# Query projection of a product-key expert layer: one accumulation over whole weight rows instead of head by head

## The chip, the cores and the metric

The kernel runs on one core of a Trainium2 chip, with one launch. The metric is the device time of that core in microseconds, from start to end of one execution. Alongside TensorE (PE), VectorE (DVE), ScalarE (ACT), GpSimd (POOL) and SyncE (SP) there are sixteen DMA engines. SyncE issues the plain transfers on one queue, GpSimd issues the gathers of experts on another, and both queues share the sixteen DMA engines.

## The reference

One step of a decoder layer for 1024 prompt tokens and 8 x 4 sampled tokens: conditioned norm, a combined projection, forgetting attention and a convolution module side by side, a projection back, a second norm, and then a layer of single-neuron experts (PEER) which is where the change lies. Cut to that layer:

```python
q = (hb @ w_query).reshape(128, 8, 2, 128)            # 1024 x 2048 weights: 8 heads, 2 halves, 128 wide
s = jnp.einsum('nhpd,hpkd->nhpk', q, sub_keys)        # 128 keys per half
s1, i1 = lax.top_k(s[:, :, 0], 16)
s2, i2 = lax.top_k(s[:, :, 1], 16)
cand = s1[..., :, None] + s2[..., None, :]            # 16 x 16 candidates
top, sel = lax.top_k(cand.reshape(...), 16)           # 16 experts per head and token
g = jax.nn.softmax(top, axis=-1)
act = gelu(einsum('nd,nhkd->nhk', hb, expert_u[eidx]))
out = einsum('nhk,nhkd->nd', g * act, expert_v[eidx])
```

`hb` is the second norm of the block's tokens (h2), 128 x 1024. Each of the 128 (head, rank) pairs picks one expert per token, that is a row of 2048 floats (1024 of u, 1024 of v) out of 16384.

## The kernel before

A first part of the program (up to some 620 us) computes the conditioning, the combined projection and the sampled attention. The change is in `tail`, the second part. It works through nine token blocks: t = 0 to 7 are the 128-token blocks of the prompt, t = 8 (`NB`) holds the 32 sampled tokens. For each block every engine runs the same list of `STEPS` steps (`step(s, t, nk)`): attention (steps 0 to 15), the convolution's end and the projection back (`S_CONV`), the residual and the second norm (`S_X1`), the routing (`S_ROUTE`), and the gates (`S_GATE`). The order is written out by hand and is the same on all engines; semaphores count what is done.

Between the steps of block t the engines work off the 128 expert groups of block t - 1. `iterate` does this: after step s every engine runs `PLAN[s]` groups. A group is one (head, rank) pair: GpSimd gathers 128 rows of 8 KB into one of eight slots of `ring` (L1128), VectorE forms the 128 dot products with h2 (L1535), ScalarE makes the gate's diagonal (L1247 to L1257), TensorE adds the weighted rows into the banks YY (L1691). A slot is free again when TensorE's sums have read it. PLAN sums to 128. In block 0 there are no experts of an earlier block: `PLAN_0` puts the first 33 groups of block 0 itself behind its own first heads, and block 1 spreads the remaining 95 over its steps in the proportions of PLAN. After block 8's steps the 32 groups of the sampled rows run by themselves.

The routing of a block, steps `S_ROUTE` on, is this:

- At step S_ROUTE TensorE writes the fold of h2 (32 small products, L1655, into the banks TT and SS; for the sampled rows eight transposes, L1650). ScalarE copies it to `h2c` later: in block 0 at step S_ROUTE + 1, otherwise at the start of the next block (`fold_h2`, L1232 and L1234).
- The weights of the query projection come head by head: `load_wq` (L1013) loads 256 columns of all 1024 rows, 1024 runs of 1 KB, into one of three buffers `wq`; the third is shared with the attention's keys. SyncE issues load h + 3 when the products of head h are done (semaphore `qd_done`).
- For head h, at an even step, TensorE does 16 products (two halves, eight chunks of 128 rows; L1672) into the bank M0. ScalarE copies the two halves to `qh` (L1208; L1204 for the sampled rows). At the odd step TensorE forms the scores with the keys (L1664) into V0 and ScalarE copies them (L1214).
- Two steps behind, VectorE runs `shortlist` (the best 16 of each half, from L1305 on) and `choose` (the best 16 of 256 sums, L1323 to L1343). Behind the last head `write_indices` (L1359 to L1369) gives GpSimd the indices of the block's experts; `write_gates` (from L1375) makes the gates. In block 0 every head hands over its indices by itself.

A block ends on VectorE with the product of the sums and the gate (L1544). The next block's gathers need the indices and free slots. SyncE's order is written out too: `tail_io(t)` issues keys, the block input `xb` (L1063) and the eight query loads, then `prefetch(t + 1)`, then the store of the block before.

Of the kernel before, what the change touches and what calls it, by code (L numbers as in the profile page):

```python
# [23 lines left out]
P = 128  # L24
D = 1024
DC = D // P
# [5 lines left out]
H = 8  # L32
# [16 lines left out]
def some(n):  # L49

    return not isinstance(n, int) or n > 0
# [824 lines left out]
NK = 128  # L876
# [6 lines left out]
FOLD = 2  # L883
# [5 lines left out]
S_CONV = 2 * H  # L889
S_X1 = S_CONV + 12  # L890
S_ROUTE = S_X1 + 7
S_GATE = S_ROUTE + 4
STEPS = S_GATE + 2 * H
S_STATE = 4
S_KEEP = 6

PLAN = [2, 2, 2, 3] * 4 + [2, 1, 1, 1, 2, 2, 1, 1, 2, 2, 2, 2] + [2, 1, 1, 1, 1, 2, 2] + [4, 4] + [3, 3] * 7 + [4, 4] + [3, 2]

PLAN_0 = [0] * (S_GATE + 1) + [2] * 12 + [3] * 3
LOWEST = -3.0e38  # L900
# [13 lines left out]
def tail(nc, I, O, S, K):  # L914

    with ExitStack() as ctx:
# [3 lines left out]
        ring = sb("ring", [P, RING, 2 * D])  # L920
        w_o = sb("w_o", [P, DC, D])
        shared = sb("shared", [P, 2 * SEQ])
        wq = [sb(f"wq{i}", [P, DC, 2 * NK]) for i in range(2)] + [shared[:, :].rearrange("p (k n) -> p k n", k=DC)]
        subk = sb("subk", [P, H, 2, NK])
        V = sb("V", [P, NB, DA])
        kh = [shared[0:AUG, i * SEQ:(i + 1) * SEQ] for i in range(2)]
# [6 lines left out]
        fT = sb("fT", [P, DC, P])  # L933
# [66 lines left out]

        @block.sync
        def _(sp):
            wqv = I["w_query"].rearrange("(k p) n -> p k n", p=P)

            def load_wq(t, h):
                b = h % 3
                if h > 2:
                    sp.wait_ge(qd_done, H * t + h - 2)
                elif b == 2:
                    sp.wait_ge(s_done, H * min(t + 1, NB))  # L1010
                elif t:
                    sp.wait_ge(qd_done, H * t - 1 + b)
                sp.dma_start(wq[b][:, :, :], wqv[:, :, h * 2 * NK:(h + 1) * 2 * NK]).then_inc(wq_in[b], 16)  # L1013

            def load_k(t, h):
                n, nk = H * t + h, keys_of(t)
                if n >= 2:
                    sp.wait_ge(s_done, n - 1)
                sp.dma_start(kh[n % 2][:, 0:nk], S["kT"][:, h, 0:nk]).then_inc(k_in[n % 2], 16)

            def prefetch(t):
                nk = keys_of(t)
                if t:
                    sp.wait_ge(s_done, H * t)
                    sp.wait_ge(m_ready, H * t)
                    sp.wait_ge(conv_done, t)
                    sp.wait_ge(qd_done, H * t - 2)
                sp.dma_start(qTb[:, :, :], S["qT"][:, :, t * P:(t + 1) * P]).then_inc(q_in, 16)
                sp.dma_start(mask[:, 0:nk], S["mask"][:, SEQ - P - t * P:SEQ - P - t * P + nk]).then_inc(mask_in, 16)
                sp.dma_start(win[:, :, :], S["uT"][:, :, t * P:t * P + P + W - 1]).then_inc(win_in, 16)  # L1030
                load_k(t, 0)
                load_k(t, 1)

            def load_sampled():

                sp.wait_ge(pv_done, H * NB)
                sp.dma_start(state, I["state_conv"].rearrange("n w c -> (n w) c").rearrange("(g p) c -> p g c", g=2))\
                    .then_inc(smp_in, 16)
                sp.dma_start(ue[:, :, :, W - 1:], S["uTs"].rearrange("p c (n q) -> p c n q", n=NS)).then_inc(smp_in, 16)
                sp.wait_ge(qd_done, H * NB)  # L1040
                sp.dma_start(fT[:, 0:CC, 0:TS], S["attTs"]).then_inc(smp_in, 16)  # L1041
                sp.wait_ge(x1_ready, NB)
                sp.dma_start(gate[0][0:TS, :], S["gate_s"][0]).then_inc(smp_in, 16)


            rest = [(xb[:, :], I["x_prompt"][0:P, :]), (gate[0][:, :], S["gate"][0])]
            rest += [(w_o[:, k, :], I["w_o"][k * P:(k + 1) * P, :]) for k in range(DC)]
            rest += [(subk[:, :, :, :], I["subkT"]), (gate[1][:, :], S["gate"][1])]
            assert len(rest) == REST

            def tail_io(t):
                r = height(t)
                if t < NB:
                    for h in range(2, H):
                        load_k(t, h)
                        if t == 0:
                            for dst, src in rest[2 * (h - 2):2 * (h - 1)]:
                                sp.dma_start(dst, src).then_inc(rest_in, 16)
                else:
                    load_sampled()  # L1060
                if t:
                    sp.wait_ge(x1_kept, t)
                    sp.dma_start(xb[0:r, :], I["x_prompt"][t * P:(t + 1) * P, :] if t < NB else I["x_sample"])\  # L1063
                        .then_inc(x_in, 16)
                load_wq(t, 0)
                load_wq(t, 1)
                for h in range(2, H):
                    load_wq(t, h)
                if t < NB - 1:
                    prefetch(t + 1)  # L1070

            def store_y(e):
                sp.wait_ge(y_ready, e + 1)
                dst = O["y_sample"] if e == NB else O["y_prompt"][e * P:(e + 1) * P, :]
                sp.dma_start(dst, yb[0:height(e), :]).then_inc(y_out, 16)


            for dst, src in ((cw[:, :, :], I["conv_wT"]), (cv[:, :, :], I["conv_v"])):
                sp.dma_start(dst, src).then_inc(conv_in, 16)
            prefetch(0)  # L1080
            sp.dma_start(V[:, :, :], O["v_prompt"].rearrange("(b p) n -> p b n", p=P)).then_inc(V_in, 16)
            tail_io(0)
            for i in range(1, NB + 1):
                tail_io(i)
                store_y(i - 1)
            sp.dma_start(gate[1][0:TS, :], S["gate_s"][1]).then_inc(gate_in, 16)
            store_y(NB)
            sp.wait_ge(y_out, 16 * (NB + 1))
# [48 lines left out]
        def _(act):  # L1137
# [7 lines left out]
            def step(s, t, nk):  # L1145
                r = height(t)
# [45 lines left out]
                                           scale=sgT[:, 1, c, 0:1], bias=modT[:, 24 + c, 0:1])  # L1192
                    a.then_inc(fT_ready, 1)

                if s == S_ROUTE + 1:
                    if not some(t):
                        fold_h2(0)
                if S_ROUTE <= s < S_ROUTE + 2 * H and (s - S_ROUTE) % 2 == 0:
                    h = (s - S_ROUTE) // 2
                    act.wait_ge(qd_done, H * t + h + 1)  # L1200
                    made = M0[:, 0:2 * P].rearrange("p (g t) -> p g t", g=2)
                    if smp:

                        act.activation(qh[:, :, :].rearrange("p g (q t) -> p g q t", t=TS),  # L1204
                                       made[:, :, 0:TS].unsqueeze(2).to_broadcast([P, 2, P // TS, TS]),
                                       ACT.Copy).then_inc(qh_ready, 1)
                    else:
                        act.activation(qh[:, :, :], made, ACT.Copy).then_inc(qh_ready, 1)  # L1208
                if S_ROUTE <= s < S_ROUTE + 2 * H and (s - S_ROUTE) % 2:
                    h = (s - S_ROUTE) // 2  # L1210
                    act.wait_ge(sc_done, H * t + h + 1)
                    if some(t) or h:
                        act.wait_ge(sc_free, H * t + h)
                    act.activation(sc[:, :, :].rearrange("p g k -> p (g k)"), V0[:, 0:2 * NK],  # L1214
                                   ACT.Copy).then_inc(sc_ready, 1)
# [50 lines left out]
        def _(v):  # L1266
# [123 lines left out]
            def step(s, t, nk):  # L1390
# [84 lines left out]
                    v.tensor_scalar(Pm[0:r, :], xb[0:r, :], a[:, 4:5], None, ALU.mult).then_inc(xs_ready, 1)  # L1475
                if s == S_X1 + 6 and smp:
                    modulate(r)
                if S_ROUTE + 2 <= s < S_ROUTE + 2 + 2 * H:
                    (choose if (s - S_ROUTE) % 2 else shortlist)(t, (s - S_ROUTE - 2) // 2)

                if s == S_ROUTE + 1 + 2 * H and some(t):
                    write_indices(t)
                if S_GATE < s < S_GATE + 2 * H and (s - S_GATE) % 2 and not some(t):
                    h = (s - S_GATE) // 2
# [75 lines left out]
        def _(pe):  # L1560
# [18 lines left out]
            def step(s, t, nk):  # L1579
# [61 lines left out]
                if s == S_X1 + 5:  # L1641
# [1 line left out]
                    for c in range(DC):  # L1643
                        mm = pe.transpose(SS[:, c * P:c * P + r], Pm[0:r, c * P:(c + 1) * P], ident[0:r, 0:r])
                    mm.then_inc(x1T_done, 1)
                if s == S_ROUTE:
                    pe.wait_ge(fT_ready, t + 1)
                    if smp:
                        for c in range(DC):
                            mm = pe.transpose(TT[:, c * P:(c + 1) * P], fT[:, c, :], ident[:, :])  # L1650
# [4 lines left out]
                                    mm = pe.matmul(bank[copy * HALF:(copy + 1) * HALF, c * P:(c + 1) * P],  # L1655
                                                   fT[:, c, g * HALF:(g + 1) * HALF], ident[:, :], start=True, stop=True)
                    mm.then_inc(h2_done, 1)
                if S_ROUTE <= s < S_ROUTE + 2 * H and (s - S_ROUTE) % 2:
                    h = (s - S_ROUTE) // 2
                    pe.wait_ge(qh_ready, H * t + h + 1)  # L1660
                    if some(t) or h:
                        pe.wait_ge(sc_ready, H * t + h)
                    for g in range(2):
                        mm = pe.matmul(V0[:, g * NK:(g + 1) * NK], qh[:, g, :], subk[:, h, g, :], start=True, stop=True)  # L1664
                    mm.then_inc(sc_done, 1)
                if S_ROUTE <= s < S_ROUTE + 2 * H and (s - S_ROUTE) % 2 == 0:
                    h = (s - S_ROUTE) // 2
                    b = h % 3
                    pe.wait_ge(wq_in[b], 16 * ((2 if b == 2 else 3) * t + h // 3 + 1))
                    for g in range(2):  # L1670
                        for k in range(DC):
                            mm = pe.matmul(M0[:, g * P:g * P + r], wq[b][:, k, g * NK:(g + 1) * NK], fT[:, k, 0:r],  # L1672
                                           start=(k == 0), stop=(k == DC - 1))
                    mm.then_inc(qd_done, 1)

            def project_out(g, chunks, r):
# [125 lines left out]
```

## Time and profile before

| what | value |
|---|---|
| median of 3 runs | 3812.92 us (3812.56 to 3818.82) |
| the profiled execution's own time | 3811.95 us |
| its span, first to last instruction | 3810.0 us |
| TensorE, VectorE, ScalarE, GpSimd busy | 81%, 65%, 41%, 33% of the span |
| moved by DMA | 1291.72 MB, of it 1124.27 MB by the gathers' queue |
| query loads | 72 of 1024 KB each |

Busy times are of one execution. TensorE's records are modelled at their ends, so a busy TensorE may still be waiting on something; the DMA share is the mean busy share of the core's sixteen DMA engines and can read a little over 1. In a timeline each row gives the start and the length in microseconds, the engine, the line, the operation, the tile written and read, and in brackets the idle time before it with what ended it.

### The profile page before, as it was taken

The numbers are of one execution on the slowest core, as the hardware profiler recorded it, in microseconds if no ns is written. First come the engines' busy times: TensorE is split into PE (matmuls) and PEld (weight loads), VectorE is DVE, ScalarE is ACT, GpSimd is POOL, SyncE is SP. The second block draws the span as 40 slices with busy tenths as digits, with TensorE's granted clock in tenths as the row PEclk, the third lists the DMA queues.
The fourth block names the chain that finished last, engine by engine and source line by source line (L and its number), as shares of the span: only waits on it lengthen the run. The fifth ranks groups of instructions, "written<-read, shape, count | busy, mean of one in ns | idle before, by whom it ended". The sixth has DMA issues, their size and how long they took to land.

```text
span 3810.0 us, 44007 instructions
## 1 busy us (share of the span) xinstructions
PE 3081.3 (81%) x11576; PEld 1398.5 (37%) x11576; DVE 2461.8 (65%) x6391; ACT 1552.8 (41%) x4275; POOL 1267.0 (33%) x1139
## 2 busy tenths in 40 slices
PE   8999975578878886888788768887887788757887
PEld 2576632333433342334233423343343334312341
DVE  0232224588787587768766876687667766856785
ACT  0244311256345534542554345435543554334333
POOL 0000030134334433443434333434343334434443
PEclk9899986799999988998899889989998899889879
DMA  9511154589999999999999989999999999989998
GB/s 360 61 43 53 36 192 138 189 313 407 401 387 403 401 409 360 408 407 406 367 407 402 399 339 406 403 398 367 407 406 391 346 409 407 407 334 417 410 398 367
DMA packets 300854, 1291.72 MB, mean 339 GB/s; under 512 B 39382, under 2 KB 135526, under 8 KB 165284
## 3 DMA queue, kind: packets, MB, share of 16 engines
q0 software_dynamic: 156672, 1124.27, 73.5%
q1 hardware_dynamic: 143916, 164.51, 13.8%
q8 instruction: 92, 1.51, 0.2%
q14 instruction: 174, 1.43, 0.1%
HBM read 1271.34 MB, written 17.79 MB: 338 GB/s over the span
## 4 chain that ended last, share of the span: by engine, by line
DMA 28%; PE 22%; DVE 17%; issue 9%; ACT 6%; SPq 1%; POOL 0%; DVEq 0%; POOLq 0%; ACTq 0%
DMA ring<-experts_dram,idxc 28%; PE YY L1691 13%; DVE ring L1535 5%; PE M L1672 3%; PE TT L1678 3%; DVE yac L1282 2%; ACT gw L1249 1%; ACT dg L1257 1%; SPq L1041 1%; ACT L1247 1%; ACT ga L1247 1%; DVE eq L1338 1%; DVE eq L1341 1%; DVE sel L1343 1%; PE SS L1566 1%
## 5 line engine op out<-in xcount | busy, mean ns | idle before, releaser
L1691 PE MATMUL YY<-ring,dg 128*64 128x512 f32 (+1 forms) x4224 | 1802.4, 666 | 581.9 <-ACT dg L1257 561.1
L1128 POOL DMA_INDIRECT ring<-experts_dram,idxc x1056 | 1218.3, 1154 | 1830.1 <-PE YY L1691 1633.3
L1535 DVE CUSTOM_DVE_ANT_0 ring<-ring,h2c 128x1024 f32<-128x1024 f32 x1056 | 1271.7, 1225 | 594.1 <-DMA ring<-experts_dram,idxc 584.4
L1691 PEld LDWEIGHTS YY<-ring,dg 128*64 128x64 f32 (+1 forms) x4224 | 512.1, 147 | 1650.4 <-ACT dg L1257 920.1
L1247 ACT ACTIVATE ga<-act 128x1 f32<-128x1 f32 x1056 | 210.8, 200 | 968.9 <-DVE act L1535 965.9
L1257 ACT ACTIVATE dg<-fold,gw 128x64 f32<-128x64 f32 x1024 | 356.0, 348 | 50.7 <-ACT gw L1249 2.6
L1249 ACT ACTIVATE gw<-ga,gc 128x1 f32<-128x1 f32 x1056 | 311.0, 295 | 35.0 <-ACT ga L1247 1.0
L1282 DVE SCALAR_TENSOR_TENSOR yac<-win,cw,yac 128x128 f32<-128x128 f32 x960 | 262.7, 347 | 0.0
L1672 PEld LDWEIGHTS M<-fT,wq 128*128 128x128 f32 x1728 | 202.0, 196 | 49.7 <-issue 48.4
L1672 PE MATMUL M<-fT,wq 128*128 128x128 f32 (+1 forms) x1728 | 211.5, 282 | 0.4 <-DMA wq<-w_query_dram 0.4
L590 PE MATMUL A<-w_in,hT 128*128 128x512 f32 (+1 forms) x432 | 192.6, 606 | 5.4 <-ACT kTb L415 3.6
L1208 ACT ACTIVATE qh<-M 128x256 f32<-128x256 f32 x64 | 24.6, 384 | 360.2 <-PE M L1672 360.2
L702 POOL DMA_INDIRECT pages<-cache_dram,k_idx x32 | 30.2, 943 | 398.0 <-POOLq L207 388.6
L1678 PE MATMUL TT<-w_o,fT 128*128 128x512 f32 (+1 forms) x288 | 137.9, 624 | 8.2 <-DVE fT L1457 6.8
L572 PEld LDWEIGHTS A<-hT,w_in 128*128 128x128 f32 x1152 | 139.2, 202 | 4.2 <-issue 4.2
L572 PE MATMUL A<-hT,w_in 128*128 128x128 f32 (+1 forms) x1152 | 139.9, 284 | 0.0
L1247 ACT ACT_TABLE_LOAD x96 | 123.2, 1283 | 12.1 <-DVE act L1535 10.3
L590 PEld LDWEIGHTS A<-w_in,hT 128*128 128x128 f32 (+1 forms) x432 | 79.0, 185 | 112.3 <-issue 106.1
L1566 PE MATMUL SS<-shared,t_qT 66*128 66x512 f32 (+1 forms) x192 | 89.0, 576 | 26.3 <-ACT h2c L1234 17.4
L1575 PEld LDWEIGHTS V<-V,t_PT 128*128 128x128 f32 x656 | 79.7, 194 | 53.4 <-issue 46.2
L147 PE MATMUL A<-wa,cT 128*9 128x512 f32 x192 | 87.2, 609 | 10.8 <-DMA wa<-w_ada_dram 10.8
L1575 PE MATMUL V<-V,t_PT 128*128 128x64 f32 x656 | 88.9, 283 | 5.1 <-DMA V<-v_prompt_dram_out 4.8
(304 smaller groups left out, 2514.4 us busy)
## 6 DMA issues: line engine op xcount, KB each, us to landing
wq<-w_query_dram SPq DMA_DIRECT2D x54, 1024.0 KB, 31.2
wa<-w_ada_dram SPq DMA_DIRECT2D x12, 2048.0 KB, 10.3
shared<-w_query_dram SPq DMA_DIRECT2D x18, 1024.0 KB, 31.8
ring<-experts_dram,idxc POOLq DMA_INDIRECT x1056, 14.5
w_in<-w_in_dram SPq DMA_DIRECT2D x8, 772.0 KB, 11.8
shared<-kT_scratch SPq DMA_DIRECT2D x16, 264.0 KB
w_in<-w_in_dram SPq DMA_DIRECT2D x1, 4096.0 KB, 20.6
xb<-x_prompt_dram SPq DMA_DIRECT2D x8, 512.0 KB, 5.4
```

The source lines that it names most:

```text
L572: mm = pe.matmul(A[half][:, (j % CC) * P:(j % CC) * P + r], w_in[:, k, ZG + j * P:ZG + (j + 1) * P], h[:, k, 0:r], start=(k == 0), stop=(k ...
L590: mm = pe.matmul(A[2 + j][0:r, :], h[:, k, 0:r], w_in[:, k, j * DA:(j + 1) * DA], start=(k == 0), stop=(k == DC - 1))
L1128: pool.indirect_dma_start(ring[:, k % RING, :], None, I["experts"], bass.IndirectOffsetOnAxis(idxc[:, k:k + 1], 0)).then_inc(g_in[k % RING ...
L1247: act.activation(ga[:, a:a + 1], act8[:, a:a + 1], ACT.Gelu).then_inc(gelu_done, 1)
L1249: act.activation(gw[:, a:a + 1], ga[:, a:a + 1], ACT.Copy, scale=gc[:, k:k + 1]).then_inc(gelu_done, 1)
L1257: act.activation(dg[:, k % DG, :], fold2[:, :], ACT.Copy, scale=gw[:, a:a + 1]).then_inc(diag_done, 1)
L1282: own.step(v.scalar_tensor_tensor(out_of(c), rows_of(c, k), cw[:, c, k:k + 1], out_of(c), ALU.mult, ALU.add))
L1535: v.tensor_tensor_reduce(out=u, in0=u, in1=h2, scale=1.0, scalar=0.0, op0=ALU.mult, op1=ALU.add, accum_out=act8[:, k % RING:k % RING + 1]) ...
L1575: mm = pe.matmul(V0[:, h * HD:(h + 1) * HD], PTs[:, b * P:(b + 1) * P], V[:, b, h * HD:(h + 1) * HD], start=(b == 0), stop=(b == nk // P - 1))
L1672: mm = pe.matmul(M0[:, g * P:g * P + r], wq[b][:, k, g * NK:(g + 1) * NK], fT[:, k, 0:r], start=(k == 0), stop=(k == DC - 1))
L1678: mm = pe.matmul(TT[0:r, g * 512:(g + 1) * 512], fT[:, k, 0:r], w_o[:, k, g * 512:(g + 1) * 512], start=(k == 0), stop=(k == DC - 1), skip ...
L1691: mm = pe.matmul(YY[o, half * 512:(half + 1) * 512], dg[:, k % DG, 0:w], ring[:, k % RING, D + half * 512:D + (half + 1) * 512], start=(k ...
```

## The change

The loads take whole rows: load h brings rows 128 h to 128 h + 127 of the query weights, 128 runs of 8 KB. With 128 rows no head can be finished, so the projection takes eight new steps, S_ROUTE to S_ROUTE + 7. In each, TensorE multiplies one chunk into all sixteen query halves (16 products), which are accumulated side by side in the four banks of SS and TT. The heads follow from `S_HEAD` = S_ROUTE + 8 on, with two steps each: ScalarE's copy of a head's two halves out of SS or TT one step ahead, then TensorE's scores, ScalarE's copy, VectorE's shortlist and choice. As SS and TT are taken, the fold of h2 moves behind the heads (step S_HEAD + 15); in block 0 it stays ahead of the projection, and TensorE waits there until ScalarE has copied it out. STEPS grows from 55 to 62, and PLAN is written anew: 12 groups in the eight chunk steps, 48 in the sixteen steps of the heads, 3 behind; before it had 8, 42 and 13 over the routing's steps. The 65 groups ahead of the routing stay as they were.

```diff
-S_GATE = S_ROUTE + 4
+S_HEAD = S_ROUTE + DC
+S_GATE = S_HEAD + 3
-PLAN = [...] + [4, 4] + [3, 3] * 7 + [4, 4] + [3, 2]
+PLAN = [...] + [2, 1] * 4 + [0] + [3] * 16 + [2, 1]
 # SyncE
-                sp.dma_start(wq[b][:, :, :], wqv[:, :, h * 2 * NK:(h + 1) * 2 * NK]).then_inc(wq_in[b], 16)
+                sp.dma_start(wq[b][:, :], I["w_query"][h * P:(h + 1) * P, :]).then_inc(wq_in[b], 16)
 # ScalarE
-                if s == S_ROUTE + 1:
+                if s == S_ROUTE:
                     if not some(t):
                         fold_h2(0)
-                if S_ROUTE <= s < S_ROUTE + 2 * H and (s - S_ROUTE) % 2 == 0:
-                    h = (s - S_ROUTE) // 2
-                    act.wait_ge(qd_done, H * t + h + 1)
-                    made = M0[:, 0:2 * P].rearrange("p (g t) -> p g t", g=2)
+                if S_HEAD <= s + 1 < S_HEAD + 2 * H and (s + 1 - S_HEAD) % 2 == 0:
+                    h = (s + 1 - S_HEAD) // 2
+                    act.wait_ge(qd_done, DC * (t + 1))
+                    if some(t) or h:
+                        act.wait_ge(sc_done, H * t + h)
+                    made = (SS, TT)[h // 4][:, h % 4 * 2 * P:(h % 4 + 1) * 2 * P].rearrange("p (g t) -> p g t", g=2)
 # VectorE
-                if S_ROUTE + 2 <= s < S_ROUTE + 2 + 2 * H:
-                    (choose if (s - S_ROUTE) % 2 else shortlist)(t, (s - S_ROUTE - 2) // 2)
-                if s == S_ROUTE + 1 + 2 * H and some(t):
+                if S_HEAD + 1 <= s < S_HEAD + 1 + 2 * H:
+                    (shortlist if (s - S_HEAD) % 2 else choose)(t, (s - S_HEAD - 1) // 2)
+                if s == S_HEAD + 2 * H and some(t):
                     write_indices(t)
 # TensorE
-                if s == S_ROUTE:
+                if s == (S_HEAD + 2 * H - 1 if some(t) else S_ROUTE):
                     pe.wait_ge(fT_ready, t + 1)
+                    if some(t):
+                        pe.wait_ge(qh_ready, H * t + H)
                     ...
-                    for g in range(2):
-                        for k in range(DC):
-                            mm = pe.matmul(M0[:, g * P:g * P + r], wq[b][:, k, g * NK:(g + 1) * NK], fT[:, k, 0:r],
-                                           start=(k == 0), stop=(k == DC - 1))
+                if S_ROUTE <= s < S_ROUTE + DC:
+                    k = s - S_ROUTE
+                    b = k % 3
+                    if k == 0:
+                        pe.wait_ge(fT_ready, t + 1)
+                        if not some(t):
+                            pe.wait_ge(cur_ready, FOLD)
+                    pe.wait_ge(wq_in[b], 16 * ((2 if b == 2 else 3) * t + k // 3 + 1))
+                    for i in range(2 * H):
+                        mm = pe.matmul((SS, TT)[i // H][:, i % H * P:i % H * P + r], wq[b][:, i * NK:(i + 1) * NK], fT[:, k, 0:r],
+                                       start=(k == 0 and i % 4 == 0), stop=(k == DC - 1), skip_group_check=True)
                     mm.then_inc(qd_done, 1)
```

## Rows read from the trace of the kernel before

**Rows 1.** The page's chain that ended last, by engine.

```profile
DMA 28%; PE 22%; DVE 17%; issue 9%; ACT 6%; SPq 1%; POOL 0%; DVEq 0%; POOLq 0%; ACTq 0%
```

**Rows 2.** Busy time by stretch, block 3: stretch, length, engines, clock, DMA, GB/s.

```profile
1492.00:1674.00 182.00, 147.15 (x419) 51.22 (x420) 127.74 (x301) 106.08 (x268) 75.01 (x64) 0.93 1.00 398
...
1695.00:1821.00 126.00, 102.64 (x415) 51.22 (x415) 103.76 (x295) 38.88 (x140) 47.03 (x42) 0.88 1.02 403
```

**Rows 3.** The same view: PE, PEld, DVE, ACT, POOL; block 1's heads.

```profile
998.00:1096.00 98.00, 87.87 (x383) 44.88 (x381) 89.35 (x271) 30.61 (x112) 38.48 (x34) 0.97 1.02 396
```

**Rows 4.** DMA queues from 2440 to 2520 us, gathers and query loads.

```profile
DMA packets 7483, 32.94 MB, mean 412 GB/s; under 512 B 496, under 2 KB 3888, under 8 KB 3888
...
q1 hardware_dynamic: 3443, 3.47, 12.9%
```

**Rows 5.** DMA queues from 3740 to 3785 us, gathers alone.

```profile
DMA packets 2604, 18.98 MB, mean 422 GB/s; under 512 B 288, under 2 KB 288, under 8 KB 288
```

**Rows 6.** Timeline of TensorE, start of block 3's routing.

```profile
1673.79 0.43 PE L1655 MATMUL TT<-ident,fT 128*64 128x128 f32 x2
...
1679.13 3.84 PE L1672 MATMUL M<-fT,wq 128*128 128x128 f32 x32
1682.90 4.99 PE L1691 MATMUL YY<-ring,dg 128*64 128x512 f32 x16
...
1688.46 6.01 PE L1691 MATMUL YY<-ring,dg 128*64 128x512 f32 x16
...
1698.17 1.93 PE L1691 MATMUL YY<-ring,dg 128*64 128x512 f32 x4
```

**Rows 7.** Timeline of VectorE, first heads of block 3.

```profile
1695.16 0.48 DVE L1305 MAX8 best<-sc 128x8 f32<-128x128 f32 x2
...
1713.76 0.48 DVE L1305 MAX8 best<-sc 128x8 f32<-128x128 f32 x2
...
1720.86 1.23 DVE L1535 CUSTOM_DVE_ANT_0 ring<-ring,h2c 128x1024 f32<-128x1024 f32 x1 [1.51 <-DMA ring<-experts_dram,idxc]
...
1731.39 0.48 DVE L1305 MAX8 best<-sc 128x8 f32<-128x128 f32 x2
```

**Rows 8.** Timeline of block 0, its first head.

```profile
704.97 3.84 PE L1672 MATMUL M<-fT,wq 128*128 128x128 f32 x32
...
709.12 1.02 ACT L1232 ACTIVATE h2c<-TT 128x1024 f32<-128x1024 f32 x1
...
711.48 0.49 DVE L1305 MAX8 best<-sc 128x8 f32<-128x128 f32 x2 [16.54 <-ACT sc L1214]
```

**Rows 9.** Timeline of VectorE, end of block 3.

```profile
1839.47 0.98 DVE L1365 SCALAR_TENSOR_TENSOR idxn<-sel 64x64 int32<-64x64 f32 x4
...
1859.07 1.23 DVE L1544 TENSOR_TENSOR t_PT<-YY,gate 128x1024 f32<-128x1024 f32 x1 [2.96 <-PE YY L1691]
```

**Rows 10.** Timelines of block 1: TensorE's fold, VectorE's first shortlist and end.

```profile
981.55 0.43 PE L1655 MATMUL TT<-ident,fT 128*64 128x128 f32 x2
...
997.74 0.49 DVE L1305 MAX8 best<-sc 128x8 f32<-128x128 f32 x2 [4.06 <-ACT sc L1214]
...
1123.90 1.23 DVE L1544 TENSOR_TENSOR t_PT<-YY,gate 128x1024 f32<-128x1024 f32 x1 [3.03 <-PE YY L1691]
```

**Rows 11.** DMA issues at 1720 and 1551 us: KB each, us to landing.

```profile
shared<-w_query_dram SPq DMA_DIRECT2D x1, 1024.0 KB, 26.4
...
t_xb<-x_prompt_dram SPq DMA_DIRECT2D x1, 512.0 KB, 10.4
```

**Rows 12.** Timelines of block 8: TensorE's transposes, VectorE's first shortlist to end.

```profile
3547.68 1.97 PE L1650 MATMUL TT<-ident,fT 128*128 128x128 f32 x8
...
3565.12 0.48 DVE L1305 MAX8 best<-sc 128x8 f32<-128x128 f32 x2
...
3707.30 0.78 DVE L1502 COPY idxc<-idxn 32x32 int32<-32x32 int32 x4
...
3722.35 1.23 DVE L1544 TENSOR_TENSOR t_PT<-YY,gate 128x1024 f32<-128x1024 f32 x1 [3.02 <-PE YY L1691]
```

More of the change, by code:

```diff
@@ L895 @@
 S_KEEP = 6
-PLAN = [2, 2, 2, 3] * 4 + [2, 1, 1, 1, 2, 2, 1, 1, 2, 2, 2, 2] + [2, 1, 1, 1, 1, 2, 2] + [4, 4] + [3, 3] * 7 + [4, 4] + [3, 2]
+PLAN = [2, 2, 2, 3] * 4 + [2, 1, 1, 1, 2, 2, 1, 1, 2, 2, 2, 2] + [2, 1, 1, 1, 1, 2, 2] + [2, 1] * 4 + [0] + [3] * 16 + [2, 1]
 PLAN_0 = [0] * (S_GATE + 1) + [2] * 12 + [3] * 3
@@ L922, in tail @@
         shared = sb("shared", [P, 2 * SEQ])
-        wq = [sb(f"wq{i}", [P, DC, 2 * NK]) for i in range(2)] + [shared[:, :].rearrange("p (k n) -> p k n", k=DC)]
+        wq = [sb(f"wq{i}", [P, 2 * H * NK]) for i in range(2)] + [shared]
         subk = sb("subk", [P, H, 2, NK])
@@ L1002, in _ @@
         def _(sp):
-            wqv = I["w_query"].rearrange("(k p) n -> p k n", p=P)
             def load_wq(t, h):
@@ L1208, in step @@
                         act.activation(qh[:, :, :], made, ACT.Copy).then_inc(qh_ready, 1)
-                if S_ROUTE <= s < S_ROUTE + 2 * H and (s - S_ROUTE) % 2:
-                    h = (s - S_ROUTE) // 2
+                if S_HEAD <= s < S_HEAD + 2 * H and (s - S_HEAD) % 2 == 0:
+                    h = (s - S_HEAD) // 2
                     act.wait_ge(sc_done, H * t + h + 1)
@@ L1657, in step @@
                     mm.then_inc(h2_done, 1)
-                if S_ROUTE <= s < S_ROUTE + 2 * H and (s - S_ROUTE) % 2:
-                    h = (s - S_ROUTE) // 2
+                if S_HEAD <= s < S_HEAD + 2 * H and (s - S_HEAD) % 2 == 0:
+                    h = (s - S_HEAD) // 2
                     pe.wait_ge(qh_ready, H * t + h + 1)
@@ L1665, in step @@
                     mm.then_inc(sc_done, 1)
[L1666 to L1669, printed above, removed]
-                    for g in range(2):
-                        for k in range(DC):
-                            mm = pe.matmul(M0[:, g * P:g * P + r], wq[b][:, k, g * NK:(g + 1) * NK], fT[:, k, 0:r],
-                                           start=(k == 0), stop=(k == DC - 1))
+                if S_ROUTE <= s < S_ROUTE + DC:
[9 more added lines that the diff above has]
+                                       start=(k == 0 and i % 4 == 0), stop=(k == DC - 1), skip_group_check=True)
                     mm.then_inc(qd_done, 1)
```

## Prediction

> **What bounds the kernel now.** I read the chain of waits first, then busy time by stretch, the queues of a stretch with and without query loads, and last the orders of TensorE and VectorE around the routing. In the chain [rows 1] the reader should see that no engine owns the end: transfers hold 28%, TensorE 22%, VectorE 17%. So a stretch has to be asked for its own limit. In block 3 (attention of token block 3, experts of block 2, some 370 us) the stretch up to the routing and the stretch of the heads both run with DMA at 1.00 to 1.02 of full and 398 to 403 GB/s, while VectorE is busy 128 of 182 and 104 of 126 us [rows 2]. In block 1, where fewer expert groups are left, the heads' stretch has VectorE busy 89 of 98 us [rows 3]: there VectorE is as much the limit as the transfers. What small packets cost is the difference between two stretches: with query loads in it the core moves 32.94 MB in 80 us (412 GB/s), 3.47 MB of them from the query queue [rows 4]; with gathers alone 18.98 MB in 45 us, 422 GB/s [rows 5]. At 0.422 MB/us the other 29.47 MB take 69.9 us, so 3.47 MB took 10.1 us: 0.343 MB/us for packets of 1 KB.
>
> In the order of the engines the thing to see is when the first head reaches VectorE. In block 3 TensorE starts the routing (the fold of the norm) at 1673.79, and the first shortlist runs at 1695.16, 21.4 us later [rows 6, 7]. From there eight heads are worked off with fifty-five expert groups between them.
>
> **The change, part by part.**
>
> *Order of the projections.* Before, a head needs its own 16 products; after, the first head needs all 128, since each chunk of 128 rows adds to all sixteen halves. The number of products and weight loads stays. Sixteen take 3.84 us and the next work starts 3.77 us after they did [rows 6], so a pass is 8 x 3.77 = 30.2 us. Between the chunks the new plan puts 12 expert groups on TensorE. A group's sums cost 1.25 us when four stand back to back (4.99), 1.50 in the other run of four (6.01), 1.93 alone [rows 6]; I take 1.50, since TensorE will always have a chunk to run between them, and keep the ends. From the last chunk to the first shortlist, copy, score and copy: in block 0 the products end at 704.97 + 3.84 = 708.81, the shortlist starts at 711.48, and a copy of 1.02 us of the norm lay between [rows 8]: 1.65 us. From routing start to first shortlist is then 30.2 + 12 x 1.50 + 1.65 = 49.9 us against 21.4: **28.5 us later** per block. The moved fold is no longer in it.
>
> *What comes after the first shortlist.* VectorE's pace for one head with six groups is 1731.39 - 1713.76 = 17.63 us, 1.51 of it a wait for a gather [rows 7], so 16.1 us of its own work. After the change no query load competes there and six gathers take 6 x 1.049 MB / 0.422 = 14.9 us, so I expect 16.1: VectorE becomes the limit of this stretch. Eight heads with 48 groups take 128.8 us; the last three groups (3 x 1.15, taking the spacing from a dot of 1.23 that overlaps the next) stand behind the indices, so these are written after 125.4 us. Indices to the output product took 1859.07 - 1839.47 = 19.6 us before, with nine groups [rows 9]. After, six groups are left: 19.6 less 3.45, leaves 16.1; in it the last dots paid for gathers that come 2.5 us apart (1.049 MB / 0.422) where a dot takes 1.2, which a ring that is full after a stretch led by VectorE saves once or twice: 14.5, between 13 and 16. Sum 139.9, before 1859.07 - 1695.16 = 163.9 [rows 7, 9]: **24.0 us saved**. Net for each of blocks 2 to 7: 28.5 - 24.0 = +4.5, six times 27.0.
>
> *Block 1* has 95 of 128 groups left, so 9 stand in the pass: 30.2 + 13.5 + 1.65 = 45.3 against 997.74 - 981.55 = 16.2, so +29.1. Behind it, VectorE has 35 groups instead of 48 beside the heads (128.8 - 13 x 1.15 - 2 x 1.15) and 13.4 after the indices: 124.9 against 1123.90 - 997.74 = 126.2 [rows 10]. Net **+27.8**: nothing was waiting there for transfers that could be won back.
>
> *Block 0* has no groups in the routing. TensorE folds until 704.97, then must wait for two copies of 1.02 us [rows 8], because the sums now live in the banks the fold was written to. 704.97 + 2.0 + 30.2 + 1.65 = 738.8 against 711.48: **+27.3**, behind which nothing waits for anything else. The loads of chunks 3 to 7 are hidden: three chunks give 11.3 us, and the block input, with as few packets and gathers beside it, landed in 10.4 [rows 11]. If TensorE falls to its lower level in the 2 us wait, at most one chunk (3.8 us) is added.
>
> *Block 8* (sampled rows; the same products in the same time): 49.9 against 3565.12 - 3547.68 = 17.4, +32.5; behind it 139.9 plus 0.8 for the copies of indices against 3722.35 - 3565.12 = 157.2, -16.5 [rows 12]. Net **+16.0**.
>
> *The end.* The copies of indices that start the last 32 gathers stood 3722.35 - 3707.30 = 15.1 us ahead of the output product [rows 12], with five groups left; now three, some 10.5 us ahead: **+4.5**, for those gathers then run at the transfers' pace.
>
> *The loads.* Bytes stay, 1024 packets of 1 KB become 128 of 8 KB, the size that the gathers have. Three of eight loads of a block lie in the stretch before the routing that transfers set: 3.15 MB at 0.343 against 0.422 MB/us, 9.2 - 7.5 = 1.7 us, in eight blocks **-13.7**. The other five (2.9 us per block) now lie beside TensorE's pass and I count nothing; if transfers still set the pace, they are the gain of a rival below. The Trainium skill ("DMA: Bandwidth & Descriptors", Why small descriptors are slow) puts a fixed three cycles on each packet beside one cycle for 32 bytes. By that 1 KB is 35 cycles for 32 and 8 KB 259 for 256, 8% cheaper, where rows 4 and 5 say 19%; the term would be -5 and the sum 9 us higher. I go by the rows.
>
> *Loads in the pass.* They come three deep behind a pace of 3.77 + 1.5 x 1.5 = 6.0 us per chunk, so a load has 3 x 6.0 - 3.8 = 14 us. Loads of 1 KB packets took 26.4 us in the heads' stretch, the block input with as few packets as the new loads (128, of 4 KB) 10.4 [rows 11]. With packets twice that size I estimate 12 us: hidden, with little to spare. Queued behind a late one on TensorE are the sums of the groups, and so VectorE's ring.
>
> *At nothing:* the fold in its new place (some 5 us of TensorE while VectorE is in the last head's choice; TensorE loses 30 us of products in that stretch, so there is cover); its wait for the last head's copy, long done by then; the waits for a head's copy, in the same order as before; the prefetch of the next block, which SyncE sends after chunk 5, earlier among the groups than before, so nothing behind it on the queue is later.
>
> **Sum.** 27.3 + 27.8 + 27.0 + 16.0 + 4.5 - 13.7 = +88.9, on the execution's own 3811.95: 3901. The median shown is 1 us above that, no matter here.
>
> **Bounds.** Sums at 1.25 or 1.93: -23 or +40. A head's pace up to the 17.63 of rows 7: 1.5 x 7 in seven blocks, +73; below 16.1 nothing, it is instructions only. The five loads won as well: -23. A half-rate chunk in block 0: +4. From +43 to +206; for my case alone 3855 to 4000.
>
> **Rivals.**
> 1. *The ring hides the late first head.* Eight slots hold gathers that landed in the pass, and blocks 2 to 8 come out even; block 0 and 1, the end and the loads remain: 27.3 + 27.8 + 4.5 - 13.7 = +46, 3858. For it: DMA at 1.02 in the heads' stretch [rows 2], and my +4.5 is a small difference of large terms. Against: indices of the next block end a fixed order on VectorE, which no buffer shortens.
> 2. *Faster: the transfers set every end.* Then only the price of bytes counts, with all eight loads cheaper: 8.39 MB, 24.5 - 19.9 = 4.6 us, in eight blocks -37, and only block 0's 27.3 is paid: 3802. It decides from the point where, in block 1 too, each choice of a head still ends before its gather lands. Against: VectorE's 89 of 98 us [rows 3].
> 3. *The loads are late in the pass.* If 26.4 us to land [rows 11] holds, chunk 3 ends at 3.8 + 26.4 + 3.8 = 34, chunk 6 at 64, chunk 7 at 71 instead of 48: 23 us in each of blocks 1 to 8, +184 on mine: 4085. Against: the 10.4 us. The skill speaks against it too: by "DMA: Bandwidth & Descriptors", Queues, rings and completion order, an engine drains some 9 to 17 descriptors of one ring before it turns to another, and eight per engine would go in one turn; no run before shows it for 8 KB packets.
>
> **Numbers.** My case 0.60, rival 1 0.18, rival 3 0.10, rival 2 0.08, 0.04 for what I didn't think of. The likeliest time is 3901. 3830 to 4000 holds the first two and leaves out the other two. A difference under 0.2% (7.6 us) can't be told from none in this kernel. Slower 0.90 (my case, rivals 1 and 3, part of the rest), same 0.03, faster 0.07.
>
> **What would show it.** First shortlist of block 0 near 739, of block 1 some 29 us later after its fT than before; in blocks 2 to 7 some 50 us from the first product to the first shortlist, chunks 6 us apart and no wait of TensorE for query weights; then heads 16.1 us apart with hardly a wait for gathers and DMA below 1.0; query loads landing in 8 to 14 us. I am wrong if heads stay 17 us apart with DMA full (rival 2 or a larger loss), if block 1 costs under 15 us, or if chunks stand 10 us apart behind their loads.

## The result, and the profile after

The changed kernel takes 3902.66 us (median of 4, 3897.26 to 3918.28), the kernel before 3815.28 in the same comparison: a ratio of 1.0239 [1.0222, 1.0257], slower, where 3901 was forecast. The profiled execution of after took 3897.26 us, span 3895.3; against 3811.95 of before that is +85.3, for a forecast sum of +88.9.

The page of after, its chain of what ended last by engine, answers to [rows 1]:

```profile
DVE 28%; PE 24%; DMA 14%; issue 11%; ACT 6%; SPq 1%; POOL 1%; DVEq 0%; POOLq 0%; ACTq 0%
```

Transfers have lost half of their share of the chain (28 to 14%), and VectorE has taken it (17 to 28%). Where that happens is seen in block 3, taken apart into the stretch up to the routing, the pass over the eight chunks, the heads, and what is left up to the output product (busy time by stretch: stretch, length, PE, PEld, DVE, ACT, POOL, clock, DMA share, GB/s):

```profile
1548.00:1727.00 179.00, 148.08 (x415) 52.04 (x416) 127.99 (x300) 104.96 (x264) 74.95 (x62) 0.90 0.96 390
1727.00:1775.00 48.00, 47.84 (x312) 33.82 (x311) 14.81 (x24) 11.80 (x42) 15.14 (x15) 1.00 1.01 415
1775.00:1901.00 126.00, 86.83 (x280) 33.23 (x279) 114.09 (x331) 43.11 (x150) 51.60 (x45) 0.88 0.99 393
1901.00:1917.00 16.00, 10.70 (x28) 4.14 (x28) 12.17 (x27) 9.68 (x23) 9.78 (x9) 0.79 0.96 347
```

In the pass TensorE is busy 47.84 of 48 us and VectorE 14.81; for VectorE this is a long hole (before, the stretch from the fold to the first shortlist was 21 us long, from 1674 to 1695, with VectorE busy 9.67). In the heads' stretch VectorE is busy 114 of 126 us where it was 104 [rows 2], and DMA falls just under 1. TensorE's order in that pass (start, duration; of each chunk the products of the first eight halves are shown), answering to [rows 6]:

```profile
1729.62 2.05 PE L1678 MATMUL SS<-fT,wq 128*128 128x128 f32 x16
...
1735.26 2.05 PE L1678 MATMUL SS<-fT,wq 128*128 128x128 f32 x16
...
1740.89 2.05 PE L1678 MATMUL SS<-fT,shared 128*128 128x128 f32 x16
```

The chunks stand 5.64 us apart, with no wait for a load. VectorE in the same block: the residual add ahead of the routing, the first shortlist, the next, the indices and the output product, answering to [rows 7, 9]:

```profile
1705.32 1.23 DVE L1469 TENSOR_TENSOR t_xb<-t_xb,t_PT 128x1024 f32<-128x1024 f32 x1
...
1775.98 0.49 DVE L1306 MAX8 best<-sc 128x8 f32<-128x128 f32 x2 [7.09 <-ACT sc L1215]
...
1792.06 0.48 DVE L1306 MAX8 best<-sc 128x8 f32<-128x128 f32 x2
...
1900.92 0.97 DVE L1366 SCALAR_TENSOR_TENSOR idxn<-sel 64x64 int32<-64x64 f32 x4
...
1914.40 1.23 DVE L1545 TENSOR_TENSOR t_PT<-YY,gate 128x1024 f32<-128x1024 f32 x1 [3.06 <-PE YY L1697]
```

The heads are 16.1 us apart, where 17.63 was read before, and the output product follows the indices by 13.5 us. Loads land in a third of the time (page, DMA issues: count, KB, median us to landing; 31.2 and 31.8 before):

```profile
wq<-w_query_dram SPq DMA_DIRECT2D x54, 1024.0 KB, 9.6
...
shared<-w_query_dram SPq DMA_DIRECT2D x18, 1024.0 KB, 9.3
```

To follow every block I used one mark that the change doesn't touch, VectorE's residual add that makes x1 ahead of the routing (L1469, the first of these lines; L1468 in the kernel before, in block 3 at 1652.27), and took from the timelines A = from that add to the first shortlist, B = from there to the output product, C = from there to the next block's add:

| stretch | before, us | after, us | difference | forecast |
|---|---|---|---|---|
| block 0, A | 23.5 | 49.7 | +26.2 | +27.3 |
| block 1, A + B | 161.0 | 188.7 | +27.7 | +27.8 |
| blocks 2 to 7, A (mean) | 43.0 | 69.8 | +26.8 | +28.5 |
| blocks 2 to 7, B (mean) | 163.8 | 138.7 | -25.1 | -24.0 |
| block 8, A + B | 202.7 | 237.6 | +34.9 | +16.0 |
| C, blocks 2 to 8 (mean) | 165.0 | 162.4 | -2.6 | -1.7 |
| from block 8's output product to the last one, of the sampled rows | 82.7 | 85.9 | +3.2 | +4.5 |

Blocks 2 to 7 end +1.8, +2.3, +0.3, +1.2, -2.7 and +7.3 later by A + B, 10.2 in all; C is -18.3 over seven blocks. With block 0's later work (+4.3) and its earlier start (-2.7), neither of them in the forecast, the parts add up to +85.5. The total was right, but partly because two misses cancel: block 8 cost 19 us more than forecast, the middle blocks 17 less.

Block 8 is the surprise. TensorE's order there, the same groups of products with 32 columns:

```profile
3595.33 1.97 PE L1678 MATMUL SS<-fT,wq 128*128 128x32 f32 x16
...
3600.89 1.97 PE L1678 MATMUL SS<-fT,wq 128*128 128x32 f32 x16
...
3608.02 2.04 PE L1678 MATMUL SS<-fT,shared 128*128 128x32 f32 x16
...
3615.29 1.97 PE L1678 MATMUL SS<-fT,wq 128*128 128x32 f32 x16
...
3644.18 3.62 PE L1678 MATMUL SS<-fT,wq 128*128 128x32 f32 x16
...
3654.77 3.62 PE L1678 MATMUL SS<-fT,wq 128*128 128x32 f32 x16
```

and its busy time by stretch:

```profile
3595.40:3604.50 9.10, 9.10 (x72) 7.69 (x72) 4.23 (x8) 3.69 (x13) 3.00 (x4) 1.00 1.02 423
...
3606.00:3622.00 16.00, 16.00 (x78) 9.63 (x77) 4.80 (x9) 2.92 (x11) 2.81 (x3) 0.71 1.01 420
3622.00:3634.00 12.00, 12.00 (x44) 8.09 (x43) 3.36 (x6) 1.04 (x5) 0.94 (x1) 0.50 0.87 349
3634.00:3648.00 14.00, 14.00 (x54) 11.08 (x54) 0.00 (x0) 0.78 (x4) 2.81 (x3) 0.50 0.51 178
```

Chunks start 5.6 us apart at first, then 7.1 to 7.7, then 10.6: the granted clock is 1.00 at the start, and from the fifth chunk on it is 0.50, the 1.2 GHz level, though TensorE is recorded busy 14.0 of 14.0 us. Products that took 1.97 us take 3.62, the sums of the groups queue behind them, VectorE has nothing to do and DMA falls to 0.51. VectorE's first shortlist of the block has waited 36.68 us:

```profile
3667.03 0.49 DVE L1306 MAX8 best<-sc 128x8 f32<-128x128 f32 x2 [36.68 <-ACT sc L1215]
```

In the kernel before the same products also had 32 columns, but some six groups of sums stood between the products of one head and the next, where there are now one or two between chunks. There the clock went up and down (0.68 to 1.00 in stretches of 16 us) and came to 0.86, 0.84 and 0.79 in three stretches from the start of this block's routing to its last head.

### The profile page after: what moved, and what is told of

Its sections match the earlier page's. It is cut to its first block, busy times and chain, and to the rows that moved or that the text cites. A ratio compares the mean times of both kernels' runs of the same rounds, so it can differ in the third digit from the quotient of the medians.

```text
span 3895.3 us, 44095 instructions
## 1 busy us (share of the span) xinstructions
PE 3086.1 (79%) x11576; PEld 1414.7 (36%) x11576; DVE 2459.2 (63%) x6391; ACT 1563.9 (40%) x4275; POOL 1287.8 (33%) x1139
## 4 chain that ended last, share of the span: by engine, by line
DVE 28%; PE 24%; DMA 14%; issue 11%; ACT 6%; SPq 1%; POOL 1%; DVEq 0%; POOLq 0%; ACTq 0%
DMA ring<-experts_dram,idxc 14%; PE YY L1697 11%; DVE ring L1536 10%; PE SS L1678 4%; PE TT L1678 3%; PE TT L1684 3%; DVE yac L1283 2%; DVE eq L1339 1%; DVE eq L1342 1%; DVE sel L1344 1%; ACT L1248 1%; DVE eq L1311 1%; DVE bix L1310 1%; ACT gw L1250 1%; SPq L1040 1%
## 5 line engine op out<-in xcount | busy, mean ns | idle before, releaser
L1127 POOL DMA_INDIRECT ring<-experts_dram,idxc x1056 | 1241.8, 1176 | 1859.5 <-PE YY L1697 1604.3
L1678 PEld LDWEIGHTS SS<-fT,wq 128*128 128x128 f32 x864 | 105.4, 199 | 43.4 <-issue 43.4
L1306 DVE MAX8 best<-sc 128x8 f32<-128x128 f32 x144 | 34.8, 283 | 135.3 <-ACT sc L1215 135.3
L1678 PE MATMUL SS<-fT,wq 128*128 128x128 f32 (+1 forms) x864 | 114.6, 287 | 2.1 <-issue 2.1
L1678 PE MATMUL TT<-fT,wq 128*128 128x128 f32 (+1 forms) x864 | 110.7, 283 | 0.0
L1678 PEld LDWEIGHTS TT<-fT,wq 128*128 128x128 f32 x864 | 106.2, 200 | 0.0
```

What stands on the lines that cost most here:

```text
L1127: pool.indirect_dma_start(ring[:, k % RING, :], None, I["experts"], bass.IndirectOffsetOnAxis(idxc[:, k:k + 1], 0)).then_inc(g_in[k % RING ...
L1678: mm = pe.matmul((SS, TT)[i // H][:, i % H * P:i % H * P + r], wq[b][:, i * NK:(i + 1) * NK], fT[:, k, 0:r], start=(k == 0 and i % 4 == 0) ...
```

## The experiments

Each was timed beside the kernel before. Marks A, B and C are those of the table.

**1. Packets alone.** The kernel before in its old order, with the weights laid out per head on the host, so that a head's load is 128 packets of 8 KB:

```diff
-            wqv = I["w_query"].rearrange("(k p) n -> p k n", p=P)
+            wqv = I["w_query"]
...
-                sp.dma_start(wq[b][:, :, :], wqv[:, :, h * 2 * NK:(h + 1) * 2 * NK]).then_inc(wq_in[b], 16)
+                sp.dma_start(wq[b][:, :, :], wqv[h]).then_inc(wq_in[b], 16)
...
-        "w_o": g["w_o"][0], "w_query": g["peer_w_query"][0],
+        "w_o": g["w_o"][0], "w_query": g["peer_w_query"][0].reshape(DC, P, H, 2 * NK).transpose(2, 1, 0, 3),
```

> The order of the kernel before, head by head, with the query weights laid out by the host so that one head's 256 columns of a chunk's row stand together: each load is 128 packets of 8 KB. Same results as before. My theory (1 KB packets cost 0.343 against 0.422 MB/us, and the order is what loses time): the transfers set blocks 2 to 8 here, so a block gains up to 4.6 us, in all 25 to 37 us: 3778 to 3790. Rival (the small packets' extra busy share overlaps with the gathers and costs nothing): 3815, within 0.2%.

Measured 3788.48 against 3811.11, ratio 0.9944 [0.9928, 0.9961]: inside the expected range, though the gain is 22.6 us and not the 25 to 37 of the theory. A head's load landed in 9.5 us where it took 31.2:

```profile
wq<-w_query_dram SPq DMA_DIRECT2D x54, 1024.0 KB, 9.5
```

A barely moved (43 to 45 in blocks 2 to 7), B and C lost some 2.5 us each. The eight heads themselves did not become shorter (first to last shortlist 126.1 us before, 125.8 here, mean of blocks 2 to 7); what B lost lies behind them. So packets of 8 KB are worth some 23 us by themselves, and the rest of the change costs more than the total shows: 3903 - 3788 = 114 us at equal packets. In these 114 us are the order of the projections, block 8's fall of the clock (experiment 3) and the new PLAN, which was not run by itself.

**2. The new order with packets of 1 KB.** Each load of the changed kernel as two transfers of every other KB of a row:

```diff
-                sp.dma_start(wq[b][:, :], I["w_query"][h * P:(h + 1) * P, :]).then_inc(wq_in[b], 16)
+                for a in range(2):
+                    sp.dma_start(wq[b][:, :].rearrange("p (b a n) -> p a b n", a=2, n=256)[:, a],
+                                 I["w_query"][h * P:(h + 1) * P, :].rearrange("p (b a n) -> p a b n", a=2, n=256)[:, a])\
+                        .then_inc(wq_in[b], 16)
```

> The changed kernel, each load of whole rows sent as two transfers that take every other run of 1 KB: 1024 packets of 1 KB again, the same bytes in the same buffers. My theory: a load takes 20 to 30 us to land beside the gathers instead of 9.6, the chunks of the pass are paced by their loads (about 8 to 11 us instead of 5.6), TensorE waits for query weights, and blocks 1 to 8 lose 15 to 25 us each on top of 2 us of transfers: 4030 to 4110. Rival (ring and TensorE's other work hide the later loads): only the transfers' price, 3915 to 3940.

Measured 4011.29, ratio 1.0519 [1.0501, 1.0538]: a little under the range of the theory that it supports, and far above the rival's. The page's DMA issues of this run:

```profile
wq<-w_query_dram SPq DMA_DIRECT2D x108, 512.0 KB, 15.9
...
shared<-w_query_dram SPq DMA_DIRECT2D x36, 512.0 KB, 17.7
```

and TensorE's timeline in block 3's pass:

```profile
1783.69 3.73 PE L1681 MATMUL SS<-fT,wq 128*128 128x128 f32 x16 [13.56 <-DMA wq<-w_query_dram]
...
1812.34 3.79 PE L1681 MATMUL SS<-fT,wq 128*128 128x128 f32 x16 [4.35 <-DMA wq<-w_query_dram]
```

TensorE waits for the loads and restarts at the lower clock (3.7 instead of 2.05 us; granted clock 0.65 from 1783 to 1789 us). A rises to 84 to 92 in blocks 2 to 7; B stays at 138. The loss has another shape than expected: the chunks do not come at a slower pace throughout, but there is one wait of 11.6 to 13.6 us ahead of the fourth chunk in each of blocks 2 to 7, and in three of them one of 2.3 to 4.4 ahead of the eighth. Blocks 2 to 7 lose 15 to 21 us each in A, block 1 only 6 and block 8 only 2. This is my third rival, loads late in the pass, made real in part: the new order needs the whole rows, for without them it costs another 109 us, where the rival's price was 184.

**3. Block 8 with 128 columns.** The changed kernel, with the pass of the sampled block computed for all 128 columns (the further 96 are read by nobody):

```diff
-                        mm = pe.matmul((SS, TT)[i // H][:, i % H * P:i % H * P + r], wq[b][:, i * NK:(i + 1) * NK], fT[:, k, 0:r],
+                        mm = pe.matmul((SS, TT)[i // H][:, i % H * P:i % H * P + P], wq[b][:, i * NK:(i + 1) * NK], fT[:, k, 0:P],
```

> The changed kernel, but in block 8 the products of the pass take all 128 columns of the norm (the 32 sampled rows stand there four times) instead of 32; the results used are the same. Theory (block 8 lost 35 us because the 32-column products let TensorE fall to 1.2 GHz from the fourth chunk on): the granted clock stays at 1.0 in the pass, a chunk takes some 5.6 to 7 us throughout instead of 10.6, the pass some 48 instead of 70 us: 3876 to 3886. Rival (block 8 waits for its late query loads or for the end of the sampled work before it): 3903, unchanged.

Measured 3874.62, ratio 1.0168 [1.0151, 1.0185]; 28 us under the changed kernel, 1.4 us beyond the expected range. Four times the columns make the block faster. TensorE's busy time and clock (sixth figure) in that pass:

```profile
3598.00:3614.00 16.00, 16.00 (x105) 12.55 (x105) 6.17 (x10) 4.27 (x16) 4.44 (x4) 0.91 1.02 422
3614.00:3630.00 16.00, 16.00 (x111) 11.51 (x110) 4.94 (x8) 3.36 (x13) 4.19 (x4) 1.00 1.01 420
3630.00:3644.00 14.00, 14.00 (x94) 10.13 (x93) 1.23 (x2) 1.23 (x5) 3.80 (x5) 1.00 1.00 402
```

The first half of the first chunk still runs at the lower level (3.17 us where later ones take 2.05), behind an idle gap of 3.12 us and the sums of one group; then the clock reaches 1.00 and holds it, DMA stays full, and A of block 8 falls from 100.1 to 75.1 us. With B at 137.3, A + B is 212.4: +9.7 over the kernel before, for the forecast +16.0 and the +34.9 of the 32 columns.

**4. A shorter pass.** The second half of each head gets only the first chunk's product, so that 72 of 128 products are left:

```diff
-                    for i in range(2 * H):
+                    for i in range(0, 2 * H, 1 if k == 0 else 2):
```

> The changed kernel with part of the projection left out: of each head's two halves the second gets only the first chunk, so 72 products a block instead of 128, 13.2 us less in each pass; nothing else changes. My theory (the first head's lateness is the loss; in blocks 0, 1 and 8 it is on the path, in blocks 2 to 7 the transfers are as full as VectorE): blocks 0, 1 and 8 gain 13 us each, blocks 2 to 7 at most 4 each: 3840 to 3864. Rival A (the pass is on the path in every block): 9 x 13.2 = 119 us, 3784. Rival B (the ring hides the pass): 3903.

Measured 3860.02, ratio 1.0138 [1.0115, 1.016]: in the range, but not by the way I gave for it. Of 43 us less, 30 are block 8's (A 69.9; its clock over the pass is 0.87, with half as many of the 32-column products beside the same sums) and 6 block 1's, where 13 each were expected. Block 0 gained nothing and blocks 2 to 7 one to three us each in A, given back in B (mean 140.6 instead of 138.7). In block 0 the loads are why. TensorE's timeline in its pass:

```profile
713.95 1.16 PE L1678 MATMUL SS<-fT,wq 128*128 128x128 f32 x8 [1.38 <-DMA wq<-w_query_dram]
717.73 1.16 PE L1678 MATMUL SS<-fT,wq 128*128 128x128 f32 x8 [1.72 <-DMA wq<-w_query_dram]
...
728.26 2.08 PE L1678 MATMUL SS<-fT,wq 128*128 128x128 f32 x8 [3.38 <-DMA wq<-w_query_dram]
```

and the pass of block 3 as a stretch:

```profile
1718.00:1763.00 45.00, 39.12 (x200) 23.37 (x200) 15.28 (x26) 11.19 (x39) 15.69 (x15) 0.96 1.02 413
```

In block 3 DMA is at 1.02 and TensorE no longer full; it waits 2.0 us for a load and 3.8 us for the diagonals of groups (ScalarE's `dg`), in three waits. Twelve gathers and five loads of 1.05 MB at 0.422 MB/us [rows 5] are 42 us, an estimate of how short the pass can get, however few products it has. The whole pass of 48 us is only some 6 above this floor of its transfers. This experiment therefore can't say what TensorE's products alone cost in the middle blocks.

**5. The fold alone.** The kernel before, with the fold of the second norm moved behind the last head as in the changed kernel:

```diff
-                if s == S_ROUTE:
+                if s == (S_ROUTE + 2 * H - 1 if some(t) else S_ROUTE):
...
+                    if h == 0:
+                        pe.wait_ge(fT_ready, t + 1)
```

> One part of the change alone, on the kernel before: from block 1 on, the fold of the second norm stands behind the last head's scores instead of ahead of the first head's products; loads and order of the heads as before. My theory (in the old order the transfers set blocks 2 to 8): the first head comes 5 us earlier, block 1 gains at most 5, the others up to 1 each: 3803 to 3813, hardly to be told from 3811. Rival (the fold ahead of the routing was on the path in every block): 5 x 8 = 40 us, 3771.

Measured 3813.61 against 3812.83, ratio 1.0008 [0.9997, 1.0019]: no difference (0.6 us above the expected range, within the noise). In block 1 the first shortlist came 5 us sooner (A 34.8 to 29.6) and B took 6 us more (126.2 to 132.3). In the old order the fold is worth nothing in either place, as costed; in the new order only one place was run.

**6 and 7. A slower choice of heads in both orders.** The comparison that finds a head's winners (a one-hot of 128 x 512 elements) is run three times instead of once, in the changed kernel and in the kernel before; VectorE has some 1.5 us more per head, 11.7 per block:

```diff
+                for _ in range(3):
+                    own.do(v.tensor_tensor(eq[:, :, :, :], px[:, 1:3, :].unsqueeze(3).to_broadcast([P, 2, TOP, TOP]),
+                                           io16[:, :].unsqueeze(1).unsqueeze(1).to_broadcast([P, 2, TOP, TOP]),
+                                           ALU.is_equal))
```

> The changed kernel, with the comparison that builds the one-hot table in a head's choice done three times (the same values again): 1.46 us more VectorE per head, 11.7 per block. Theory (in the new order VectorE sets the heads' stretch in every block): nearly all nine blocks pay it, 4 x 11.7 to 9 x 11.7 with 2 to 7 paying at least 6 of it: 3975 to 4008. Rival (the transfers still set the heads' stretch in blocks 2 to 7): blocks 0, 1 and 8 alone pay, 3938.

> The same threefold comparison in the kernel before. Theory (there a head takes 18.0 us by the transfers and VectorE has 16.1 of work): blocks 0 and 1 pay 11.7 each, blocks 2 to 8 hide most of it: 3834 to 3860. Rival (VectorE sets the heads there as well): 9 x 11.7 = 105, 3916.

The changed kernel took 3989.68, ratio 1.0459 [1.0442, 1.0475], +87 on its own time; the kernel before 3842.51, ratio 1.0076 [1.0061, 1.0091], +30. In the new order each block pays nearly the whole 11.7 (B is 9 to 12 us longer in every block from 1 to 8; by the total, 87 / 11.7 = 7.4 blocks); the heads of block 3 (VectorE's shortlists) stand 17.4 us apart instead of 16.1:

```profile
1813.32 0.49 DVE L1306 MAX8 best<-sc 128x8 f32<-128x128 f32 x2 [4.77 <-ACT sc L1215]
...
1830.75 0.48 DVE L1306 MAX8 best<-sc 128x8 f32<-128x128 f32 x2
...
1848.02 0.48 DVE L1306 MAX8 best<-sc 128x8 f32<-128x128 f32 x2
```

In the old order blocks 2 to 7 went from 17.7 to 18.3 us a head to 18.1 to 18.7, and only blocks 0 and 1 paid much, 13 and 10 us. Where the rest went is seen in VectorE's waits for gathers in block 3's heads (us in total, times, longest): the kernel before from 1695 to 1821 us, then the same with the threefold comparison from 1716 to 1844 us:

```profile
DVE ring L1535 <- DMA ring<-experts_dram,idxc: 15.7, 12, 2.5
...
DVE ring L1536 <- DMA ring<-experts_dram,idxc: 7.4, 6, 1.7
```

The added work filled half of the time that VectorE had waited for transfers. In the changed kernel VectorE does not wait for a single gather in the heads of block 3, and at most 1.6 us in those of any other of blocks 1 to 8. So the heads' stretch is set by VectorE after, and by gathers that land late before.

**8. What can be kept.** Experiment 1, with the fold of experiment 5 and 128-column products in block 8:

```diff
-                            mm = pe.matmul(M0[:, g * P:g * P + r], wq[b][:, k, g * NK:(g + 1) * NK], fT[:, k, 0:r],
+                            mm = pe.matmul(M0[:, g * P:(g + 1) * P], wq[b][:, k, g * NK:(g + 1) * NK], fT[:, k, 0:P],
```

> The old order with the query weights laid out head by head (the first run of this study, 3788), plus the later fold, plus 128-column products in block 8. If the old order with 8 KB packets is held by transfers alone, 3780 to 3790; if the first head's time still counts there, 3760 to 3775.

Measured 3782.51, ratio 0.9926 [0.9912, 0.994], in the range for transfers alone: the fastest of all, 30 us under the kernel before in that comparison and some 120 under the changed one. Over experiment 1 (0.9944 [0.9928, 0.9961]) it shows no sure gain; the intervals overlap.

## Why the prediction was right, and where it was off

The time was right, and so, in blocks 0 to 7, was the mechanism that made it: the first head waits for all products, VectorE stands idle in the meantime, and what it has missed it can only partly win back. In block 8 the mechanism was another. By the steps:

- **Block 0 and block 1** came out as worked out (+26.2 for +27.3, +27.7 for +27.8). With fewer or no gathers to wait for, there was nothing to win back.
- **The order of the projections** in blocks 2 to 7: 46.4 us from first product to first shortlist for 49.9, in all six blocks alike and without a gap of TensorE between the products; the first product came some 2 us later after the residual add than the fold did before, so A grew by 26.8. The chunks came 5.64 us apart for 6.0; the sums of a group cost less beside a chunk than the 1.50 taken, the lower bound of 1.25. TensorE set this pass, but by experiment 4 its transfers stand close behind: with fewer products the pass hardly gets shorter. The prediction did not see this second limit.
- **The heads' pace** was 16.1 as said, and experiments 6 and 7 show VectorE as its cause. From the first shortlist to the output product 25.1 us were won back for 24.0: 13.4 between the first and the last shortlist (126.1 to 112.7) and 11.7 behind it (37.7 to 26.0), where fewer groups are left.
- **Net of the middle blocks**: +1.7 each instead of +4.5. Rival 1 is thus nearly true there, yet not by its mechanism, a ring that holds what landed: the old order lost some 2 us a head to gathers that landed late (18.0 for 16.1), which the new one does not, and this, with the groups that now run ahead of the last head instead of behind it, happens to nearly equal the later start. The difference of two large terms was rightly marked as weak.
- **Loads in the pass** were hidden: no wait of TensorE for them, 9.6 us for an estimate of 12. Experiment 2 shows how near the other case is: at 16 to 18 us for half a load more than half of rival 3's loss is there.
- **The packets** gave -2.6 us a block in C where -1.7 was taken from [rows 4, 5]; experiment 1, with the packets alone, gave -2.4 there. It puts the whole at 15 to 27 us. The price of those rows on all bytes of eight blocks would be 37; so not every load lies where transfers set the end. By the Trainium skill ("DMA: Bandwidth & Descriptors", Why small descriptors are slow), a fixed three cycles on each packet come to 8% on these bytes, an estimate of 8 x 1.6 = 13 us; the run lies above it.
- **The fold at nothing**: experiment 5, for the old order.
- **Block 8 is the step that failed.** "The same products in the same time" is what I wrote, and the price was +16.0. It was +34.9, because in the new order TensorE's clock drops to 0.50 during this pass. I had read the clock as a matter of waits (block 0's 2 us) and never of the number of columns. Experiment 3 changes the columns alone and takes it away. That it cancelled against the middle blocks and C is luck, and the right total is not evidence for either.
- **The bounds** were not added up rightly: +206 on 3812 is 4018, not the 4000 that stands as the upper end of my case.

Rival 2 (transfers set every end, faster) fell by the 16.1 us between heads and by experiment 7. Left open: what the new PLAN alone would do; the +4.3 us in block 0's work after its first shortlist, and why single middle blocks differ by up to 10 us (-2.7 to +7.3).

## What to carry to other kernels

Before you regroup a matmul so that all outputs finish together, ask who eats the first output: a consumer that worked beside the producer stands idle for the whole pass, and gets that time back only where something else had slowed it. Separate what a change bundles: here the transfer's new shape was worth 23 us and the rest of the change cost 114, of it 28 for the clock in one block, and keeping the first without the second beats both kernels. A total that comes out right can hide two wrong terms; check them block by block against a mark that the change does not touch.

## What the runs showed of the hardware

- TensorE's clock fell from 1.00 to 0.50 without any gap in its recorded work, in a pass of products with 32 columns (block 8: busy 14.0 of 14.0 us at 0.50); in the same pass with 128 columns it rose to 1.00 within the first chunk and stayed there. The wide products were the cheaper ones, 5.6 us a chunk against 10.6. As the ends of TensorE's records are modelled, a gap within them can't be excluded. The Trainium skill ("TensorE: Matmul & The Clock Gate", HAM oscillation — how this bites in real kernels) tells of thin products that lose the clock in their waits for transfers; here it fell without such waits: no product of this pass is recorded as waiting for a load.
- A load of 1 MB beside running gathers landed in 9.6 us as 128 packets of 8 KB (9.5 in the old order, experiment 1), in 31.2 as 1024 of 1 KB; the same bytes in a third of the time, while the core as a whole moved 412 GB/s with loads of 1 KB packets among the gathers and 422 with gathers alone [rows 4, 5].
